# Attention on TensorE: a step's projections and norm sums moved ahead of its turnings and output products

## The chip, the cores and the metric

One core of a Trainium2 chip runs the whole program. The metric is the device time of one execution in microseconds. TensorE (PE) multiplies matrices, ScalarE (ACT), VectorE (DVE) and GpSimd (POOL) work on elements, and SyncE (SP) mostly issues transfers. Each engine carries out its own list of instructions in the order in which the program wrote it, and waits on semaphores for the others.

## The reference, cut to what matters

The model is an encoder of two layers with two inputs of 512 tokens, each behind 16 shared meta tokens, so 2 sequences of 528 rows. Layer 0 mixes by attention and layer 1 by a state-space scan, and a feed-forward of width 2816 follows each. The change lies in the attention of layer 0 (16 heads of 96 query and key columns, 64 value columns):

```python
q = (rmsnorm(c_q, q_norm) @ w_q_up).reshape(b, L, MLA_HEADS, QK_HEAD_DIM)
kv = (rmsnorm(c_kv, kv_norm) @ w_kv_up).reshape(b, L, MLA_HEADS, QK_NOPE_DIM + V_HEAD_DIM)
...
q = rmsnorm(q, q_head_norm)
k = rmsnorm(k, k_head_norm)
...
s = jnp.einsum('bqhd,bkhd->bhqk', qb, k, preferred_element_type=jnp.float32) * scale
p = jax.nn.softmax(s, axis=-1)
return jnp.einsum('bhqk,bkhd->bqhd', p.astype(v.dtype), v)
```

All products are of float32 precision. The kernel splits each operand into a high part and a low part and adds three products (high by high, high by low, low by high).

## The kernel before, in words

The program runs stage by stage: input projections, the attention heads (here), the output projection, the first feed-forward, the scan layer, the second feed-forward, the final norm. The heads' loop lies between about 120 and 565 us of the span.

A head is worked off in ten steps (`PER_HEAD`), five windows of 106 query rows for each of the two sequences. Step n of head j has the running number t = 10j + n. On PE a step can issue four things, in this text called by letters:

- **S**, `scores(t)` (line 1682): 6 matmuls of 264 columns into one pair of banks. It waits for `nb_ready`, which DVE's `maximum` gives when it has read the scores of step t-1 out of the same banks.
- **T**, `turn_probs(t - 1)` (line 1701): 5 transposes of the probabilities of the step before. It waits for `p_full`, which ACT's exponential gives. T(n) in this text turns the probabilities of step n, so it is issued in step n+1.
- **O**, `outputs` (line 1712): 10 matmuls of a half sequence, four times a head. `half_turns` (line 424) puts them into steps 4, 7, 9 and 1 of the next head where the head makes keys, and 4, 6, 9 and 1 otherwise.
- **R**, work for the next head. Steps 0 and 1 project the queries of the first sequence in two parts of 10 and 8 matmuls, steps 2 and 3 those of the second; both sequences use the same two banks. Steps 4 and 5 sum the squares of the queries (`query_norms`, 5 narrow matmuls each). The rest depends on the kind of head.

There are four kinds of head. **Key heads** (j = 0, 2, 4 to 12) also project the keys of the next two heads in steps 6 and 8 (12 matmuls each, `project_k`) and sum half of the keys' squares in step 9 (`key_norms`). **Value heads** (j = 3, 7, 11) project values in steps 5 to 9 (`project_v`, 12 matmuls each). **Plain heads** (j = 1, 5, 9, 13) have no R in steps 6 to 9. Value and plain heads begin with the other half of `key_norms` in step 0 and have one transpose of key factors (`turn_factors`) ahead of the projection of step 2. Head 14 is like a plain head without these two, and head 15 has no R at all.

What orders the work is written out by hand: four loops over the heads and steps, for PE (line 1764), ACT (line 2559), DVE (line 3282) and POOL (line 1251). In step n they hold, in this order:

- ACT: `other_half` (copy of half an O of the step before, into OB); in steps 2 and 4 `take_q` (query projection out of the banks, into QS); in steps 7 and 9 of a key head `square_k` and, in step 7, `copy_k`; then `high_turned` (two copies of T(n-1) into PTH), `exponentials_of` (line 2524); then in steps 2 and 4 `square_q`, in step 3 or, where j is a multiple of 4, step 1 `high_values` (VH), in step 6 `high_q` (QHI).
- DVE: `take_v` in value heads; in step 3 `take_factors` or `take_sums`; in step 7 of a key head `take_k`; then `maximum` (line 3212), `low_turned` (two subtractions into PTLa and PTLb, line 3226), `add_outputs` for the O of the step before; then chains of short operations: `key_factors` in steps 0 and 1 of value and plain heads, `query_factors` in steps 6, 7, 8 (key and value heads) or 6, 8, 9.

A projection into the shared banks waits until what was there before has been taken:

```python
def wait_prep(*use):
    n = PREP[use] - (use[0] == "v" and use[2] > 0)
    if n:
        pe.wait_ge(prep_taken, n)
```

So the projection of step 2 waits for `take_q` of the first sequence. `query_norms` waits for `q_squared`, `turn_factors` for `ks_ready` (end of DVE's `key_factors`), and `key_norms` in step 9 for `qs_ready`, the end of DVE's last `query_factors` of that head, which stands in step 8.

Of the kernel before, what the change touches and what calls it, by code (L numbers as in the profile page):

```python
# [373 lines left out]
def key_start(w):  # L374
    return w // KB * L + min(w % KB * CW, L - CW)
# [43 lines left out]
def makes_keys(j):  # L419

    return j % 2 == 0 and j + 2 < HEADS


def half_turns(x):

    return (4, 7 if makes_keys(x) else 6, 9, 11)


def half_at_turn(t, late=0):

    t -= late
    for x in (t // PER_HEAD - 1, t // PER_HEAD):
        if 0 <= x < HEADS and t - x * PER_HEAD in half_turns(x):
            return (x, *HALF_ORDER[half_turns(x).index(t - x * PER_HEAD)])
    return None


def half_number(x, s, h):

    return 4 * x + 2 * s + h  # L440
# [7 lines left out]
def last_block(x, s, h):  # L448

    return x * PER_HEAD + s * KB + (KB - 1 if h else KB // 2)  # L450
# [16 lines left out]
def encoder(nc, tensors):  # L467
# [50 lines left out]
    def mask(k, n=1):  # L518
        return const[:, C_MASK + k:C_MASK + k + n]
# [925 lines left out]
    def _(pe):  # L1445
# [3 lines left out]
        def mm(out, lhsT, rhs, start=True, stop=True):  # L1449
            ins = pe.matmul(out, lhsT, rhs, start=start, stop=stop, skip_group_check=True)  # L1450
            if now["release"] is not None:

                ins.then_inc(w_free[now["release"]], c.adds(w_free[now["release"]]))
                now["release"] = None
            return ins
# [72 lines left out]
        def sums_by_part(bank, k, src, rhs, w0=0, w1=KW):  # L1528

            n = rhs.shape[1]  # L1530
            for w in range(w0, w1):
                ins = mm(PS[0:CW, bank, k * KW:(k + n) * KW].rearrange("p (k w) -> p k w", w=KW)[:, :, w],
                         src[:, key_start(w):key_start(w) + CW], rhs)
            return ins
# [25 lines left out]
        def wait_stats(*use):  # L1560

            if STATS[use]:
                pe.wait_ge(stats_taken, STATS[use])
# [16 lines left out]
        def project_k(p, s, bank=A_PREP):  # L1580

            now["slot"] = unit_qk(p) % 2
            if s == 0 and p % 2:
                pe.wait_ge(wk_low, p // 2 + 1)
            elif s == 0:
                pe.wait_ge(w_full[now["slot"]], c.want(w_full[now["slot"]]))
            if p:
                wait_prep("k", p, s)
            project(pair(bank), s, range(2 * KQ, 2 * KQ + KKV), range(KQ, KQ + KKV)).then_inc(prep_full, 1)

        def project_q(x, s, part, bank=A_PREP):

            now["slot"] = unit_qk(x // 2) % 2
            of = range(x % 2 * KQ, x % 2 * KQ + KQ)
            if part == 0:
                if x % 4 == 2 and s == 0:
                    pe.wait_ge(w_full[now["slot"]], c.want(w_full[now["slot"]]))
                if x:
                    wait_prep("q", x, s)
                project(pair(bank), s, of, range(KQ), 0, Q_FIRST)  # L1600
                return
            project(pair(bank), s, of, range(KQ), Q_FIRST).then_inc(prep_full, 1)
            if x % 2 and s:
                now["release"] = now["slot"]
# [32 lines left out]
        def turn_factors(p):  # L1637

            pe.wait_ge(ks_ready, p + 1)
            wait_stats("t", p)  # L1640
            pe.transpose(PS[0:2 * KW, A_STAT, 0:CW], KS[:].rearrange("p h w -> p (h w)"), ident[0:CW, 0:CW])\
                .then_inc(stats_full, 1)

        def key_norms(p, half):

            pe.wait_ge(k_squared, NSEQ * p + half + 1)
            if half == 0:
                wait_stats("k", p)
                if p:
                    pe.wait_ge(qs_ready, 2 * p)  # L1650
            ins = sums_by_part(A_STAT, 0, SQ, mask(M_KE, 2), half * KB, (half + 1) * KB)
            if half:
                ins.then_inc(stats_full, 1)

        def query_norms(x, half):

            pe.wait_ge(q_squared, NSEQ * x + half + 1)
            if half == 0:
                wait_stats("q", x)
            ins = sums_by_part(A_STAT, 0, SQ, mask((M_QE, M_QO)[x % 2]), half * KB, (half + 1) * KB)  # L1660
            if half:
                ins.then_inc(stats_full, 1)

        def turn_sums(p):

            pe.wait_ge(rinv_ready, p + 1)
            wait_stats("s", p)
            pe.transpose(PS[0:2 * KW, A_STAT, 0:CW], SINV.rearrange("p e w -> p (e w)"), ident[0:CW, 0:CW])\
                .then_inc(stats_full, 1)
# [12 lines left out]
        def scores(t):  # L1682

            x, n = divmod(t, PER_HEAD)
            if t:
                pe.wait_ge(nb_ready, t - (score_bank(t) != score_bank(t - 1)))
            if (x, n) == (HEADS - 1, 1):
                pe.wait_ge(prep_taken, len(PREP))
            elif spare_banks(x) and n == 6:
                pe.wait_ge(prep_taken, PREP["q", x + 1, 1] + 1)  # L1690
            if n == 0:
                for ready in (k_hi, k_lo, q_hi, q_lo):
                    pe.wait_ge(ready, x + 1)
            at, s = key_start(n), n // KB
            for i, (Q, K) in enumerate(((QHI, KHI), (QHI, KLO), (QLO, KHI))):
                for h in range(2):
                    ins = mm(PS[0:CW, score_bank(t) + h, 0:QHALF], Q[x % 2][:, at:at + CW],
                             K[x % 2][:, s * L + h * QHALF:s * L + (h + 1) * QHALF], start=(i == 0), stop=(i == 2))
            ins.then_inc(sc_full, 1)

        def turn_probs(t):

            pe.wait_ge(p_full, t + 1)
            for b in range(KB):
                if t and b in (0, TURN_FIRST):
                    pe.wait_ge(pt_low, 2 * t - (b == 0))
                ins = pe.transpose(PS[0:CW, A_TURN + b // TURN_FIRST, b % TURN_FIRST * CW:(b % TURN_FIRST + 1) * CW],  # L1707
                                   PR[t % 2][:, key_start(b):key_start(b) + CW], ident[0:CW, 0:CW])
                if b in (TURN_FIRST - 1, KB - 1):
                    ins.then_inc(pt_full, 1)  # L1710

        def outputs(x, s, h):

            pe.wait_ge(pt_high, 2 * last_block(x, s, h) + 2)
            pe.wait_ge(pt_low, 2 * last_block(x, s, h) + 2)
            pe.wait_ge(v_lo, x + 1)
            if (x, s, h) != (0, 0, 0):
                pe.wait_ge(o_evicted, half_number(x, s, h))
            of = slice(h * QHALF, (h + 1) * QHALF)
            for b in range(KB):  # L1720
                low = PTL[b // TURN_FIRST][:, b % TURN_FIRST, of]
                for i, probs in enumerate((PTH[:, b, of], low)):
                    ins = mm(PS[:, A_OUT, 0:QHALF], VH[x % 2][:, s * KB + b, :], probs,
                             start=(b == 0 and i == 0), stop=(b == KB - 1 and i == 1))
            ins.then_inc(ov_full, 1)
# [38 lines left out]
        for j in range(HEADS):  # L1764
            nxt = j + 1
            for n in range(PER_HEAD):
                t = j * PER_HEAD + n
                scores(t)
                if t >= 1:
                    turn_probs(t - 1)  # L1770
                if half_at_turn(t):
                    outputs(*half_at_turn(t))
                if nxt < HEADS:
                    if nxt % 2 == 0 and n == 2:
                        turn_factors(nxt // 2)
                    if nxt % 2 and j and n == 2:
                        turn_sums(j // 2 - 1)
                    if n == 0 and nxt % 2 == 0:
                        key_norms(nxt // 2, 1)
                    if n < 4:  # L1780
                        project_q(nxt, n // 2, n % 2)
                    elif n < 6:
                        query_norms(nxt, n - 4)
                    if nxt % 4 == 0 and n >= 5:
                        project_v(nxt // 4, n - 5, A_PREP + (n - 5) % 2)
                    if makes_keys(j):
                        if n in (6, 8):
                            project_k((nxt + 1) // 2, n // 2 - 3)
                        if n == 9:
                            key_norms((nxt + 1) // 2, 0)  # L1790
        t = HEADS * PER_HEAD
        turn_probs(t - 1)
        pe.wait_ge(stats_taken, len(STATS))
# [2437 lines left out]
```

## Time and profile before

| | us |
|---|---|
| median of 3 runs | 2972.36 (2971.68 to 2973.81) |
| profiled execution, its time | 2968.89 |
| profiled execution, its span | 2967.1 |
| PE busy | 2892.1 (97%) |
| DVE busy | 1881.7 (63%) |
| ACT busy | 1181.0 (40%) |
| POOL busy | 1768.1 (60%) |

PE is busy nearly everywhere, and the chain that ended last is 77% PE. The mean granted clock of TensorE was 0.993 of full speed. A time is read against its own kind: spans and rows are of the profiled execution, which was 3.5 us below the median of the timed runs.

### The profile page before, as it was taken

To read this page: it belongs to the slowest core of one execution; us is meant where nothing else is said; L and a number is where in the kernel's file an instruction comes from. 1 tells how busy PE (TensorE), PEld (TensorE's weight loads), DVE (VectorE), ACT (ScalarE), POOL (GpSimd) and SP (SyncE) were. 2 spreads that over 40 slices of the span, in tenths; PEclk is the share of its full clock that TensorE was granted. 3 is DMA by queue.
4 is the path that set the end of the run, shared out by engine and by line. 5 is a ranking of instruction groups with operands and counts; after the bars stand their busy time and mean duration, and the time that the engine had idled before them with its cause. 6 is when DMAs were issued, how large, how long until landed. Compare 5 with 4: busy or idle time off the path is not lost.

```text
span 2967.1 us, 47774 instructions
## 1 busy us (share of the span) xinstructions
PE 2892.1 (97%) x18181; PEld 2609.0 (88%) x18181; DVE 1881.7 (63%) x2920; ACT 1181.0 (40%) x2060; POOL 1768.1 (60%) x1126
## 2 busy tenths in 40 slices
PE   8999999999999999999999999899999999999998
PEld 8999999899999999999999988577777788888776
DVE  6677777655443447766988832687878744446666
ACT  4577777523333335542211121323233433334552
POOL 4446546545777677764434444576773677777674
PEclk9999999999999999999999999999999999999998
DMA  3011010211222235431433323323223233325442
GB/s 131 26 51 36 31 49 31 102 43 60 100 98 94 99 105 196 135 112 50 139 96 111 113 100 123 119 96 126 96 96 127 67 101 106 106 100 174 156 129 84
DMA packets 200167, 290.44 MB, mean 98 GB/s; under 512 B 17159, under 2 KB 109319, under 8 KB 199943
## 3 DMA queue, kind: packets, MB, share of 16 engines
q1 hardware_dynamic: 160338, 240.07, 24.7%
q10 hardware_dynamic: 39605, 47.34, 4.8%
q8 instruction: 146, 2.39, 0.3%
q14 instruction: 78, 0.64, 0.1%
HBM read 212.43 MB, written 74.92 MB: 97 GB/s over the span
## 4 chain that ended last, share of the span: by engine, by line
PE 77%; DVE 6%; POOL 6%; issue 5%; ACT 2%; DMA 2%; SPq 1%; POOLq 0%; DVEq 0%; ACTq 0%
PE PS L1450 74%; PE PS L1707 2%; DMA Wraw<-in_w 2%; POOL Wlo L1286 1%; POOL Wlo L1346 1%; ACT PR L2530 1%; ACT PTH L2520 1%; PE PS L2071 1%; SPq L993 1%; POOL SQ L1391 1%; POOL RMS L1356 0%; DVE GD L3851 0%; POOL Wraw L1304 0%; POOL Wraw L1302 0%; PE PS L2223 0%
## 5 line engine op out<-in xcount | busy, mean ns | idle before, releaser
L1450 PE MATMUL PS<-Uhi,Whi 128*128 128x352 f32 (+2 forms) x2028 | 513.5, 329 | 15.7 <-DVE Ulo L3003 13.8
L1450 PE MATMUL PS<-Uhi,Wlo 128*128 128x352 f32 (+2 forms) x2028 | 509.0, 327 | 0.0
L1450 PE MATMUL PS<-Ulo,Whi 128*128 128x352 f32 (+2 forms) x2028 | 507.6, 326 | 0.0
L1286 POOL TENSOR_TENSOR Wlo<-Wraw,Whi 128x512 fp32r<-128x512 f32 x242 | 330.2, 1368 | 134.1 <-ACT Whi L2646 130.5
L1151 POOL TENSOR_TENSOR Whi<-Wraw,const 128x1024 fp32r<-128x1024 f32 x64 | 159.6, 2494 | 418.9 <-PE PS L1450 403.9
L1450 PEld LDWEIGHTS PS<-Uhi,Whi 128*128 128x128 f32 x2028 | 341.9, 190 | 38.1 <-issue 15.5
L1450 PEld LDWEIGHTS PS<-Uhi,Wlo 128*128 128x128 f32 x2028 | 345.2, 189 | 19.5
L1450 PEld LDWEIGHTS PS<-Ulo,Whi 128*128 128x128 f32 x2028 | 343.6, 189 | 20.0
L2646 ACT ACTIVATE Whi<-Wraw 128x512 fp32r<-128x512 f32 x242 | 151.1, 628 | 330.0 <-POOL Wraw L1304 137.4
L1450 PE MATMUL PS<-T,Whi 128*128 128x264 f32 (+1 forms) x1328 | 218.9, 288 | 2.0 <-DVE H L3535 1.9
L1450 PEld LDWEIGHTS PS<-T,Whi 128*128 128x128 f32 x1328 | 186.3, 188 | 3.0 <-DVE H L3535 2.3
L3722 DVE SCALAR_TENSOR_TENSOR YC<-XC,cols,YC 128x1052 f32<-128x1052 f32 (+1 forms) x96 | 180.7, 1882 | 3.4
L1154 POOL TENSOR_TENSOR Wlo<-Wraw,Whi 128x1024 fp32r<-128x1024 f32 x64 | 176.4, 2757 | 5.0
L3222 DVE TENSOR_SCALAR_CACHE_REDUCE PR<-PS,TOK 106x528 f32<-106x528 f32 x160 | 122.7, 767 | 86.4 <-PE PS L1450 84.5
L2520 ACT ACTIVATE PTH<-PS 106x318 fp32r<-106x318 f32 (+1 forms) x320 | 107.7, 390 | 94.5 <-PE PS L1707 94.2
L1450 PE MATMUL PS<-T,Wlo 128*128 128x264 f32 (+1 forms) x664 | 135.7, 288 | 0.0
L1450 PE MATMUL PS<-Uhi,OPS 128*128 128x264 f32 (+1 forms) x552 | 126.0, 322 | 1.3 <-DVE H L3535 0.8
L3535 DVE TENSOR_TENSOR H<-H,PS 128x528 f32<-128x528 f32 x140 | 98.2, 701 | 45.5 <-PE PS L1450 43.9
L3554 DVE TENSOR_TENSOR H<-H,PS 128x512 f32<-128x512 f32 x140 | 94.4, 685 | 49.2 <-PE PS L1450 48.9
L1450 PE MATMUL PS<-YThi,Whi 128*128 128x512 f32 x256 | 121.2, 473 | 0.6
L2530 ACT ACTIVATE PR<-PR,MX 106x528 f32<-106x528 f32 x160 | 118.5, 740 | 6.7 <-DVE PR L3222 6.7
L1707 PE MATMUL PS<-const,PR 106*106 106x106 f32 x800 | 100.1, 255 | 13.2 <-ACT PR L2530 13.1
(448 smaller groups left out, 7270.2 us busy)
## 6 DMA issues: line engine op xcount, KB each, us to landing
Wraw<-in_w SPq DMA_DIRECT2D x192, 256.0 KB, 2.9
Wraw<-in_w SPq DMA_DIRECT2D x91, 512.0 KB, 3.9
Wraw<-in_w SPq DMA_DIRECT2D x168, 128.0 KB, 2.6
xt<-XTT ACTq DMA_DIRECT2D x20, 640.0 KB, 5.6
opd<-HID SPq DMA_DIRECT2D x40, 264.0 KB, 3.4
T<-opd SPq DMA_DIRECT2D x18, 528.0 KB, 4.3
Ulo<-opd SPq DMA_DIRECT2D x17, 528.0 KB, 5.1
Ulo<-opd SPq DMA_DIRECT2D x17, 512.0 KB, 5.6
```

The source lines that it names most:

```text
L1151: pool.tensor_tensor(Whi[s][:], Wraw[s][:], ones.unsqueeze(1).broadcast_to([P, BLK, P]), ALU.mult)\
L1154: pool.tensor_tensor(Wlo[s][:], Wraw[s][:], Whi[s][:].bitcast(F32), ALU.subtract)\
L1286: pool.tensor_tensor(f.oplo[j % SLOTS], FIRST_S2 if (p, k) == (0, 6) else f.factors[k], f.ophi[j % SLOTS].bitcast(F32), ALU.subtract).then ...
L1450: ins = pe.matmul(out, lhsT, rhs, start=start, stop=stop, skip_group_check=True)
L1707: ins = pe.transpose(PS[0:CW, A_TURN + b // TURN_FIRST, b % TURN_FIRST * CW:(b % TURN_FIRST + 1) * CW], PR[t % 2][:, key_start(b):key_star ...
L2520: act.activation(PTH[:, k0:k1, key_start(n) + dup:key_start(n) + CW], PS[0:CW, A_TURN + b, 0:(k1 - k0) * CW].rearrange("p (b q) -> p b q", ...
L2530: act.activation(PR[t % 2][:], PR[t % 2][:], ACT.Exp, bias=MX[:, t % RING:t % RING + 1], scale=-1.0, accum_out=TOK[:, sums_slot(x), w:w + ...
L2646: act.activation(f.ophi[j % SLOTS], FIRST_S2 if (p, k) == (0, 6) else f.factors[k], ACT.Copy)\
L3222: vec.tensor_scalar(PR[t % 2][:].rearrange("p (h n) -> p h n", h=2), PS[0:CW, score_bank(t):score_bank(t) + 2, 0:QHALF], TOK[:, K_QS + x % ...
L3535: vec.tensor_tensor(h, h, f.down_bank(k, x), ALU.add).then_inc(f.added.sem, 1)
L3554: vec.tensor_tensor(h, h, f.down_bank(k, x), ALU.add).then_inc(f.added.sem, 1)
L3722: ins = vec.scalar_tensor_tensor(y_[:, :, to], x[:, :, of], taps[:, tap:tap + 1], y_[:, :, to], ALU.mult, ALU.add)
```

## The change

In every step of every head, R now stands between S and T; O comes last. A step read S, T, O, R and now reads S, R, T, O. Nothing is added or removed, and the orders of ACT, DVE, POOL and SP stay word for word what they were.

```diff
--- before.py
+++ after.py
@@ -1766,10 +1766,6 @@
             for n in range(PER_HEAD):
                 t = j * PER_HEAD + n
                 scores(t)
-                if t >= 1:
-                    turn_probs(t - 1)
-                if half_at_turn(t):
-                    outputs(*half_at_turn(t))
                 if nxt < HEADS:
                     if nxt % 2 == 0 and n == 2:
                         turn_factors(nxt // 2)
@@ -1788,6 +1784,10 @@
                             project_k((nxt + 1) // 2, n // 2 - 3)
                         if n == 9:
                             key_norms((nxt + 1) // 2, 0)
+                if t >= 1:
+                    turn_probs(t - 1)
+                if half_at_turn(t):
+                    outputs(*half_at_turn(t))
         t = HEADS * PER_HEAD
         turn_probs(t - 1)
         pe.wait_ge(stats_taken, len(STATS))
```

Three places of PE's list show it. PR are probabilities (T), Chi and Clo the projections' right-hand sides (R), KHI and QHI the scores (S), PTH and VH the outputs (O), SQ the norm sums; in brackets are the semaphores waited on. First, step 6 of a key head and the start of step 7. Before:

```order
L1707 MATMUL PS<-const,PR 106x106 [waits pt_low,p_full]
L1707 MATMUL PS<-const,PR 106x106 x2
L1707 MATMUL PS<-const,PR 106x106 [waits pt_low]
L1707 MATMUL PS<-const,PR 106x106
L1450 MATMUL PS<-Chi,Whi 128x264 [waits kr_taken,prep_taken,wk_low]
L1450 MATMUL PS<-Chi,Whi 128x264
L1450 MATMUL PS<-Clo,Whi 128x264 x2
L1450 MATMUL PS<-Chi,Wlo 128x264 x2
L1450 MATMUL PS<-Chi,Whi 128x264 x2
L1450 MATMUL PS<-Clo,Whi 128x264 x2
L1450 MATMUL PS<-Chi,Wlo 128x264 x2
L1450 MATMUL PS<-KHI,QHI 106x264 [waits nb_ready]
```

and now:

```order
L1450 MATMUL PS<-Chi,Whi 128x264 [waits kr_taken,prep_taken,wk_low]
L1450 MATMUL PS<-Chi,Whi 128x264
L1450 MATMUL PS<-Clo,Whi 128x264 x2
L1450 MATMUL PS<-Chi,Wlo 128x264 x2
L1450 MATMUL PS<-Chi,Whi 128x264 x2
L1450 MATMUL PS<-Clo,Whi 128x264 x2
L1450 MATMUL PS<-Chi,Wlo 128x264 x2
L1707 MATMUL PS<-const,PR 106x106 [waits pt_low,p_full]
L1707 MATMUL PS<-const,PR 106x106 x2
L1707 MATMUL PS<-const,PR 106x106 [waits pt_low]
L1707 MATMUL PS<-const,PR 106x106
L1450 MATMUL PS<-KHI,QHI 106x264 [waits nb_ready]
```

T(5) moved behind the whole key projection, and T(6), next after the scores that follow, no longer has the projection ahead of it. Second, step 9 of a key head, before (from the last of T on):

```order
L1450 MATMUL PS<-PTH,VH 128x264 [waits out_pool,o_evicted,pt_low,pt_high]
L1450 MATMUL PS<-PTLa,VH 128x264
L1450 MATMUL PS<-PTH,VH 128x264
L1450 MATMUL PS<-PTLa,VH 128x264
L1450 MATMUL PS<-PTH,VH 128x264
L1450 MATMUL PS<-PTLa,VH 128x264
L1450 MATMUL PS<-PTH,VH 128x264
L1450 MATMUL PS<-PTLb,VH 128x264
L1450 MATMUL PS<-PTH,VH 128x264
L1450 MATMUL PS<-PTLb,VH 128x264
L1450 MATMUL PS<-const,SQ 106x2 [waits qs_ready,stats_taken,k_squared]
L1450 MATMUL PS<-const,SQ 106x2 x4
```

and now (from the scores of step 9 on):

```order
L1450 MATMUL PS<-KHI,QHI 106x264 [waits nb_ready]
L1450 MATMUL PS<-KHI,QHI 106x264
L1450 MATMUL PS<-KLO,QHI 106x264 x2
L1450 MATMUL PS<-KHI,QLO 106x264 x2
L1450 MATMUL PS<-const,SQ 106x2 [waits qs_ready,stats_taken,k_squared]
L1450 MATMUL PS<-const,SQ 106x2 x4
L1707 MATMUL PS<-const,PR 106x106 [waits pt_low,p_full]
L1707 MATMUL PS<-const,PR 106x106 x2
L1707 MATMUL PS<-const,PR 106x106 [waits pt_low]
L1707 MATMUL PS<-const,PR 106x106
```

The key norm sums, with their wait for `qs_ready`, moved from behind T(8) and the outputs to right behind the scores. Third, step 2 of a plain or value head, before:

```order
L1450 MATMUL PS<-KHI,QHI 106x264 [waits nb_ready]
L1450 MATMUL PS<-KHI,QHI 106x264
L1450 MATMUL PS<-KLO,QHI 106x264 x2
L1450 MATMUL PS<-KHI,QLO 106x264 x2
L1707 MATMUL PS<-const,PR 106x106 [waits pt_low,p_full]
L1707 MATMUL PS<-const,PR 106x106 x2
L1707 MATMUL PS<-const,PR 106x106 [waits pt_low]
L1707 MATMUL PS<-const,PR 106x106
L1641 MATMUL PS<-const,KS 20x106 [waits stats_taken,ks_ready]
L1450 MATMUL PS<-Chi,Whi 128x264 [waits kr_taken,prep_taken]
```

and now:

```order
L1450 MATMUL PS<-KHI,QHI 106x264 [waits nb_ready]
L1450 MATMUL PS<-KHI,QHI 106x264
L1450 MATMUL PS<-KLO,QHI 106x264 x2
L1450 MATMUL PS<-KHI,QLO 106x264 x2
L1641 MATMUL PS<-const,KS 20x106 [waits stats_taken,ks_ready]
L1450 MATMUL PS<-Chi,Whi 128x264 [waits kr_taken,prep_taken]
```

The transpose of the key factors, with its wait for `ks_ready`, and the projection, with its wait for `prep_taken`, stand directly behind the scores.

## Rows read from the trace of the kernel before

**Rows 1.** Windows, columns in the first line: head 4.

```profile
core 0: us, PE busy (x) PEld busy (x) DVE busy (x) ACT busy (x) POOL busy (x), PEclk, DMA share, GB/s
232.08:260.03 27.95, 27.40 (x244) 27.05 (x242) 21.15 (x62) 22.66 (x56) 17.27 (x9) 1.00 0.05 13
```

**Rows 2.** Waits of PE, 120 to 570 us: total us, times, longest us.

```profile
PE PS L1707 <- ACT PR L2530: 13.1, 16, 1.2
PE PS L1450 <- DVE PR L3222: 3.8, 7, 0.6
```

**Rows 3.** Timeline of PE: steps 8 and 9 of head 4, end of head 5.

```profile
start us, us, engine line op out<-in xcount [idle before <-releaser]
253.89 0.48 PE L1450 MATMUL PS<-KHI,QHI 128*106 128x264 f32 x2 [0.55 <-DVE PR L3222]
...
256.73 0.41 PE L1450 MATMUL PS<-KHI,QHI 128*106 128x264 f32 x2
...
257.46 0.62 PE L1707 MATMUL PS<-const,PR 106*106 106x106 f32 x5
257.86 0.37 PE L1450 MATMUL PS<-PTH,VH 106*128 106x264 f32 x1
...
259.16 1.01 PE L1450 MATMUL PS<-const,SQ 128*106 128x2 f32 x10
...
282.50 0.67 PE L1707 MATMUL PS<-const,PR 106*106 106x106 f32 x5 [0.92 <-ACT PR L2530]
...
284.50 0.66 PE L1707 MATMUL PS<-const,PR 106*106 106x106 f32 x5 [0.60 <-ACT PR L2530]
```

**Rows 4.** Timeline of ACT: head 4 (steps 1, 2, 4, 6, 7), end of head 5.

```profile
237.00 0.74 ACT L2500 ACTIVATE VH<-V 106x640 fp32r<-106x640 f32 x1
237.76 0.38 ACT L2540 ACTIVATE OB<-PS 64x264 f32<-64x264 f32 x1
238.17 0.62 ACT L2469 ACTIVATE QS<-PS 128x528 f32<-128x528 f32 x1
...
244.03 0.68 ACT L2520 ACTIVATE PTH<-PS 106x318 fp32r<-106x318 f32 x2
...
249.86 0.74 ACT L2530 ACTIVATE PR<-PR,MX 106x528 f32<-106x528 f32 x1
...
250.58 1.08 ACT L2482 ACTIVATE QHI<-QS 128x1056 fp32r<-128x1056 f32 x1
251.56 0.61 ACT L2454 ACTIVATE SQ<-PS 128x528 f32<-128x528 f32 x1
...
283.02 0.68 ACT L2520 ACTIVATE PTH<-PS 106x318 fp32r<-106x318 f32 x2 [0.57 <-PE PS L1707]
283.62 0.73 ACT L2530 ACTIVATE PR<-PR,MX 106x528 f32<-106x528 f32 x1
```

**Rows 5.** Timeline of DVE: value head 3, head 4, and head 5 from 265.85.

```profile
229.09 0.69 DVE L3119 TENSOR_TENSOR V<-PS,TOK 106x512 f32<-106x512 f32 x1
...
244.51 0.49 DVE L3233 TENSOR_TENSOR PTLa<-PS,PTH 106x318 fp32r<-106x318 f32 x1 [0.19 <-ACT PTH L2520]
244.91 0.37 DVE L3233 TENSOR_TENSOR PTLb<-PS,PTH 106x212 fp32r<-106x212 f32 x1
...
252.25 0.77 DVE L3110 TENSOR_SCALAR KR<-PS,cols 64x528 f32<-64x528 f32 x1 [0.59 <-ACT SQ L2454]
253.06 0.77 DVE L3222 TENSOR_SCALAR_CACHE_REDUCE PR<-PS,TOK 106x528 f32<-106x528 f32 x1
...
256.43 0.41 DVE L3244 TENSOR_TENSOR H<-PS,OB 64x264 f32<-64x264 f32 x1
256.77 0.16 DVE L3137 TENSOR_TENSOR PS<-PS,TOK 106x10 f32<-106x10 f32 x1
...
265.85 0.18 DVE L3137 TENSOR_TENSOR PS<-PS,TOK 106x20 f32<-106x20 f32 x1
...
269.58 0.25 DVE L3189 COPY KFT<-PS 20x106 f32<-20x106 f32 x1
```

**Rows 6.** Windows: one stretch of 5 us behind the attention.

```profile
675.00:680.00 5.00, 5.00 (x34) 5.00 (x33) 2.43 (x8) 0.00 (x0) 3.69 (x2) 0.80 0.07 5
```

**Rows 7.** Timeline of PE at the start of that stretch.

```profile
675.82 1.48 PE L1450 MATMUL PS<-const,SS 128*128 128x1 f32 x12
```

## The prediction

> **What bounds the kernel now.** I read the waits of PE first. Between 120 and 570 us PE stood for only 13.1 us before turnings (T), for ACT's exponential, and for 3.8 us before scores (S), for DVE's maximum; these are 16 and 7 waits [rows 2]. The window of head 4 shows the same: PE busy 27.40 of 27.95 us, DVE 21.15, ACT 22.66 [rows 1]. So PE is the bound, and ACT and DVE have a fifth to a quarter of a head to spare. The most that any new order could win is what PE idles. The reader then goes to the timelines for one thing: how long it takes from an act of PE through ACT and DVE until PE may go on, and how much work PE has in its list between the two.
>
> **PE's pieces.** From rows 3: S 0.73 us (256.73 to 257.46), T 0.39 to 0.40 (257.46 to 257.86), O 1.30 (257.86 to 259.16). S is six matmuls, so two of 264 columns take 0.245; the query projection is then 1.22 (10 matmuls, even steps) or 0.98 (8, odd steps), and keys about 1.47 (12) and values about 1.41 (12 of 256 columns), all estimates from S. What follows a T directly is about 0.08 longer, so I put 0.81 for an S there. A norm sum takes 0.87 (259.16 to the head's end at 260.03) [rows 1, 3].
>
> **The ways through the other engines.** In rows 3 and 4, T starts at 282.50, its copies on ACT at 283.02 (+0.52), the exponential at 283.62 (+0.60), the next T at 284.50 (+0.88). T to T over ACT therefore takes 1.92 to 2.00 us; I use 0.48 + 0.56 + 0.88 = 1.92, since without a wait the starts lie closer. On DVE the subtractions start 0.48 behind the copies (244.03 to 244.51) [rows 4, 5], and the pair takes 0.69 (0.40 to the second, 0.37 for it less an overlap of about 0.08). So a T holds DVE's list up to 0.48 + 0.48 + 0.69 = 1.65 us after its start. A maximum lets the next S start 0.83 later (253.06 to 253.89) [rows 3, 5].
>
> **The change part by part.** No instruction is added, so every term is a wait. The gain first: the 3.8 us before S fall in step 8 of the seven key heads, and I subtract them (0.54 each). Of the 13.1 us nearly all lie where no R stands (steps 8 and 9 of plain heads, head 15), where the order does not change; they stay.
>
> *(a) Step 7 of key heads, step 6 of plain heads and of head 14.* The head-of-list work between T(n-2) and T(n-1) was R of the step before plus S; it now is S plus R of the step itself, and here that R is empty. PE comes after 0.39 + 0.81 = 1.20 us, ACT needs 1.92. A wait of 0.72, 12 times: 8.6 us.
>
> *(b) Step 8 of key heads.* S waits for the maximum of step 7, ahead of which DVE has `take_k`, which needs ACT's `square_k`, which stands behind the exponential of step 6 and `high_q`. From T(5): 1.04 to the exponential, 0.72 to QHI (249.86 to 250.58), 0.98 to the square (251.56), 0.69 to KR on DVE (252.25), 0.81 to the maximum (253.06), 0.83 to S [rows 3 to 5]: 5.07. T(5) used to be issued before the key projection and is now behind it. PE needs 0.39 + 0.81 + 0.72 (wait a) + 0.44 + 1.30 = 3.66. A wait of 1.41, 7 times: 9.9 us.
>
> *(c) Step 9 of key heads.* The key norms wait for the end of the last query chain on DVE. From T(7): 1.65, then `add_outputs` 0.34 (256.43 to 256.77), then the chain's three short operations, 0.2 apart, about 0.62, and 0.05 to PE [rows 5]: 2.66. Ahead of the norms PE now has T and S, 1.20, where before it had the key projection, S, T and O, 4.4 us (253.89 to 259.16 less an S) [rows 3]. A wait of 1.46, 7 times: 10.2 us. Queued behind it are the norms, T(8) and O.
>
> *(d) Step 2 of the eight even heads.* The projection waits for `take_q`. ACT starts OB about 0.23 behind O's end (an estimate from T's start to the copies, 0.52, less the first transposes), takes 0.41 (237.76 to 238.17), then QS 0.62 [rows 4] and 0.04 to PE: 1.30, against 0.73 for S. A wait of 0.57. In heads 4, 8 and 12 `high_values` (0.76, 237.00 to 237.76) stands ahead of OB and delays it by about 0.55. Head 0 has no O in step 1: from T(0), 0.48 + 0.56 + 0.72 + 0.66 = 2.42 against 1.20, a wait of 1.2. Sum: 7 x 0.57 + 3 x 0.55 + 1.2 = 6.8 us.
>
> *(e) Steps 0 to 2 of plain and value heads (7).* DVE's list reads, behind T(9) in step 0: subtractions (1.65), `add_outputs` (0.37), six short operations of the key chain at 0.21 (1.27; the first of the second part is at 265.85 [rows 5]), maximum. It starts 3.29 after T(9), so S of step 2 may start at 4.12; PE is there after 0.39 + 0.81 + 0.98 + 0.39 + 1.30 = 3.87: a wait of 0.25. Then 0.72 for the maximum, 0.69 and 1.27 for subtractions and second part, so `ks_ready` comes 2.73 after that maximum began, 1.90 after S could start. The transpose behind S comes after 0.79. A wait of 1.11. `take_q` is hidden under it. Sum 7 x 1.36 = 9.5 us.
>
> *(f) Step 4 of heads 1 to 14.* S waits for the maximum of step 3, ahead of which stand, from T(1): 1.65, 0.37, and the short copy of factors or sums (0.25 [rows 5]); with 0.83 that is 3.11. PE needs 0.39 + 0.81 + 0.98 + 0.39 = 2.57. A wait of 0.54, 14 times: 7.6 us.
>
> *(g) Steps 8 and 9 of value heads (3).* From T(6): 1.65, 0.37 for `add_outputs`, 0.62 for a query chain, 0.61 for V (row 229.09 [rows 5]), 0.83: 4.08 against T 0.39, S 0.81, R 1.41, T 0.39 = 3.00. With the step before, 1.15 each: 3.4 us.
>
> *(h) Small ones.* In step 5 `square_q` ends 0.05 after PE is there (15 times, 0.7 us). In head 14 ACT's list is full from step 5 on and gets 0.3 us behind: 0.3.
>
> Sum: 8.6 + 9.9 + 10.2 + 6.8 + 9.5 + 7.6 + 3.4 + 1.0 - 3.8 = 53.2 us. Steps with R of their own (1, 3, 5) give more cover than before, but had no wait. DMAs keep their places in every queue, and POOL's inputs, `square_q` and `take_factors`, come later by what the head grows by before them, so its work moves along.
>
> The profiled execution took 2968.89 us, with its span of 2967.1; 2968.9 + 53.2 = 3022.1. It was 3.5 us under the median, 2972.36, from which I forecast **3025.5 us**.
>
> **Bounds.** Each wait is a difference of two paths of 1.2 to 5 us. If each of the some 80 is 0.2 us too long by my reading, the sum is 37; if as much too short, 69. That gives 3009 to 3042 for this case.
>
> **Rivals.**
>
> *1. The later turnings bring cover, and the other waits don't appear: not slower.* The mechanism would be that each T with an R before it finds its exponential ready, as all but 16 now do, and that step 8's S loses its 0.54. It decides if ACT and DVE reach `take_q`, the key chain and `qs_ready` before PE does. For it speaks the spare fifth of both engines; against it that their lists put these behind the copies and subtractions of a T which PE now issues last in the step. It gives 2972.4 - 3.8 = 2968.6, or up to 2961 if a part of the 13.1 goes too.
>
> *2. Only T waits.* PE waits for the exponential where R is empty, (a), and before step 8's S, (b), but (c) to (g), whose semaphores the trace never shows to be waited for, are shorter than I read. 8.6 + 9.9 - 3.8 = 14.7: 2987.
>
> *3. The clock falls too.* In the stretch from 675 us the granted clock was 0.80 on average over 5 us, a mix of full speed and half (2.4 and 1.2 GHz) [rows 6]; before it fell PE had done twelve one-column matmuls [rows 7], as norms are. At 0.80 a stretch of 5 us gives away 1.0 us, and with its tail perhaps 1.7. In step 9 of a key head 1.46 us of waiting will stand right at five narrow matmuls, and steps 7 and 8 wait as well. One or two falls in each of seven key heads would add 7 or 14 x 1.7 = 12 or 24 us: 3037 to 3049. Against it: norms stand next to T already in every head and the clock was 1.00 over head 4 [rows 1].
> The Trainium skill ("TensorE: Matmul & The Clock Gate", "A second HAM failure mode: psum-queue depth-cycling") says that short idles between groups of matmuls can be enough to make the clock swing between its two levels. By that rule the change costs more than its waits; by the trace, where head 4 with its wait of 0.55 us and three groups of norms kept a clock of 1.00, it does not.
>
> *4. Nothing happens*, since PE's order does not decide: 2972. The three places of the order speak against it.
>
> **How the numbers follow.** Forecast 75%, rival 1 4%, rival 2 8%, rival 3 10%, rival 4 3%. What this kernel's measurement can tell from no change is about 0.2%, 6 us. Faster: half of rival 1, 2%. Same: the other half and rival 4, 5%. Slower: 93%. The range takes in the bounds of the forecast and the near half of rival 3, and leaves out rivals 1, 2 and 4 and the far half of 3, 20% together: 3001 to 3046.
>
> **What would show it.** In the waits of PE between 120 and 620 us the total rises from about 19 to about 70 us. S waits for DVE (line 3222) in step 4 of each head and step 8 of key heads, (b) and (f); the norm sums of step 9 wait for DVE's chain (line 3176), (c); the transpose of line 1641 waits for line 3160, (e); a projection waits for ACT's line 2469, (d); T waits for line 2530 some 12 times more, (a). DVE and ACT keep their busy times. A key head grows from 28.0 to about 32 us, a value head by 3, a plain head by 2.6. Without waits at (c) and (e) the forecast is wrong; with a granted clock under 0.98 in the heads, rival 3 has come.

## The result and the profile after

The changed kernel took 3033.4 us (median of 4 runs, 3030.65 to 3034.82) against 2972.4 before (four runs as well): 61.0 us more, a ratio of 1.0203 with a 95% interval of 1.0190 to 1.0216. A second set of runs of the same kernel (e8 below) gave 1.0203 again, 1.0188 to 1.0219. Its profiled execution took 3034.8 us with a span of 3033.0, 65.9 more than before's span.

The waits of PE in the changed kernel, 120 to 640 us (total us, times, longest), answer to [rows 2]:

```profile
PE PS L1707 <- ACT PR L2530: 19.4, 28, 1.2
PE PS L1450 <- DVE PR L3222: 16.7, 24, 1.3
PE PS L1450 <- DVE TOK L3176: 9.4, 7, 1.3
PE PS L1641 <- DVE KS L3160: 6.2, 7, 0.9
PE PS L1450 <- ACT QS L2469: 4.9, 8, 1.1
```

Where two kinds of wait stood there are now five, and a single one of 0.2 us for line 2475. Those for lines 3176, 3160 and 2469 were never seen before: the norm sums of step 9, the transpose of key factors and the projection of step 2. The numbers 7, 7 and 8 are the key heads, the plain and value heads, and the even heads. Waits for the exponential rose from 16 to 28, by the 12 that term (a) names. The letters (a) to (h) are the terms of the prediction.

The timeline of PE in the changed kernel, steps 6 to 9 of head 4 and the start of head 5 (start, us, what, idle before), answers to [rows 3]:

```profile
271.20 0.62 PE L1707 MATMUL PS<-const,PR 106*106 106x106 f32 x5
...
273.12 0.66 PE L1707 MATMUL PS<-const,PR 106*106 106x106 f32 x5 [0.56 <-ACT PR L2530]
...
276.27 0.48 PE L1450 MATMUL PS<-KHI,QHI 128*106 128x264 f32 x2 [1.26 <-DVE PR L3222]
...
278.94 0.47 PE L1450 MATMUL PS<-KHI,QHI 128*106 128x264 f32 x2
...
281.24 1.06 PE L1450 MATMUL PS<-const,SQ 128*106 128x2 f32 x10 [1.34 <-DVE TOK L3176]
282.17 0.91 PE L1707 MATMUL PS<-const,PR 106*106 106x106 f32 x5
282.76 0.57 PE L1450 MATMUL PS<-PTH,VH 106*128 106x264 f32 x1
...
285.11 0.64 PE L1450 MATMUL PS<-KHI,QHI 128*106 128x264 f32 x2
```

T(5) at 271.20 and T(6) at 273.12 stand 1.92 apart, which is the way through ACT. S of step 8 stood 1.26 us, the norms of step 9 for 1.34. What follows the norms shows the second loss: T took 0.59 to the next start instead of 0.39, and O from 282.76 to 285.11, 2.35 instead of 1.30. The clock had fallen, as the window says (columns as in [rows 1], granted clock third from the end):

```profile
282.00:286.00 4.00, 4.00 (x24) 4.00 (x24) 1.55 (x3) 2.38 (x6) 0.00 (x0) 0.57 0.47 131
```

The best measure of what the order costs is the time from one S to the next, since it holds a wait and what the wait does to the first matmuls behind it. These are the durations of steps 0 to 9, worked out from the starts of S in the timelines (a wait before S thus counts in the step that it ends):

| head | kernel | steps 0 to 9, us | head |
|---|---|---|---|
| 2 (key) | before | 2.48 3.40 2.51 2.18 3.30 2.13 2.76 3.10 2.84 3.30 | 28.00 |
| 2 | after | 2.41 3.48 2.98 2.95 3.40 2.12 2.64 4.67 2.66 4.96 | 32.27 |
| 5 (plain) | before | 3.43 3.42 2.52 2.19 3.29 2.12 2.50 1.13 2.31 3.93 | 26.84 |
| 5 | after | 3.61 3.69 3.64 2.56 3.40 2.12 3.28 1.12 2.34 3.76 | 29.52 |
| 3 (value) | before | 3.44 3.41 2.52 2.19 3.29 3.61 3.85 2.60 2.60 3.83 | 31.34 |
| 3 | after | 3.30 3.69 3.66 2.57 3.41 3.58 3.90 2.61 3.81 3.94 | 34.47 |

The growth of step 7 of a key head is (a) and (b), of step 9 (c), of step 2 (d) or (e), of step 3 (f), of step 6 of a plain head (a), of step 8 of a value head (g). Step 0 of head 5 after is lengthened by the clock's fall that began in head 4: in heads 1 and 9 it took 3.30.

**The ledger of the 65.9 us.** Heads 0 to 14 took 480.6 us from first S to first S of head 15, against 421.4: 59.2 more. Four falls of the clock lie in them. Their price I take from equal steps with and without one (4.15 against 2.66 in step 8 of head 0, 6.17 against 4.96 in step 9 of head 4 and 3.61 against 3.30 in the step after it, and so on): 5.9 us. The waits are then worth 53.3 us. Head 15 and its end were 0.6 shorter. The heads began 3.2 us later and the stages after them took 4.1 longer. Neither can be put down to the change: the profile of e8, the same program, began its heads at 119.99 (before: 119.36) and took 2405.0 us from the last S to the end (before: 2406.4, changed: 2410.5).

### The profile page after: what moved, and what is told of

Its sections match the earlier page's. It is cut to its first block, busy times and chain, and to the rows that moved or that the text cites. A ratio compares the mean times of both kernels' runs of the same rounds, so it can differ in the third digit from the quotient of the medians.

```text
span 3033.0 us, 47774 instructions
## 1 busy us (share of the span) xinstructions
PE 2918.4 (96%) x18181; PEld 2620.9 (86%) x18181; DVE 1884.3 (62%) x2920; ACT 1180.9 (39%) x2060; POOL 1766.3 (58%) x1126
## 4 chain that ended last, share of the span: by engine, by line
PE 75%; DVE 9%; POOL 5%; issue 5%; ACT 3%; DMA 2%; SPq 1%; POOLq 0%; DVEq 0%; ACTq 0%
PE PS L1450 72%; PE PS L1707 2%; DMA Wraw<-in_w 1%; ACT PTH L2520 1%; POOL Wlo L1286 1%; ACT PR L2530 1%; DVE PR L3222 1%; POOL Wlo L1346 1%; PE PS L2071 1%; DVE GD L3851 1%; POOL SQ L1391 0%; DVE PTLa L3233 0%; SPq L993 0%; POOL RMS L1356 0%; PE PS L2223 0%
## 5 line engine op out<-in xcount | busy, mean ns | idle before, releaser
L3233 DVE TENSOR_TENSOR PTLa<-PS,PTH 106x318 fp32r<-106x318 f32 (+1 forms) x160 | 78.0, 487 | 120.9 <-ACT PTH L2520 119.8
```

The lines of the kernel that those rows point to most:

```text
L3233: vec.tensor_tensor(PTL[b][:, :, at], PS[0:CW, A_TURN + b, 0:(k1 - k0) * CW].rearrange("p (b q) -> p b q", q=CW)[:, :, dup:], PTH[:, k0:k1 ...
```

## The experiments

What each run gave beside the kernel before on the same chip, with the growth of heads 0 to 14 in its profile and the falls of the clock within them:

| run | median us | ratio, 95% interval | heads 0 to 14, us over before | falls in the heads |
|---|---|---|---|---|
| changed | 3033.4 | 1.0203 (1.0190 to 1.0216) | +59.2 | 4 |
| e1_norms9_back | 3019.9 | 1.0166 (1.0149 to 1.0183) | +49.5 | 1 |
| e2_keys_back | 3009.2 | 1.0132 (1.0115 to 1.0149) | +40.0 | 1 |
| e3_outputs_last | 2972.1 | 1.0005 (0.9996 to 1.0015) | +1.2 | 0 |
| e4_steps0to3 | 3004.9 | 1.0120 (1.0103 to 1.0137) | +32.2 | 1 |
| e5_chain_first | 3014.7 | 1.0141 (1.0125 to 1.0156) | +46.6 | 3 |
| e6_high_q_later | 3032.2 | 1.0199 (1.0184 to 1.0215) | +62.7 | 6 |
| e7_before_high_q | 2970.4 | 0.9996 (0.9987 to 1.0005) | -1.9 | 1 |
| e8_after_again | 3031.9 | 1.0203 (1.0188 to 1.0219) | +65.3 | 4, two of them 11 us long |

The kernel before measured 2971.0 to 2971.1 in these sets, 1.3 to 1.4 us under the 2972.4 of the first set, so a difference between medians of two sets is good to no better than that. In e1, e2 and e4 the edit adds 19 lines, so that lines 2530, 3222, 3160 and 2469 are 2549, 3241, 3179 and 2488 there. The experiments follow in the order in which they settle the theory: first which half of the edit costs, then which term, then through which engine's list.

### e3: only the output products moved

```diff
-                if half_at_turn(t):
-                    outputs(*half_at_turn(t))
                 if nxt < HEADS:
 ...
+                if half_at_turn(t):
+                    outputs(*half_at_turn(t))
```

> The kernel before, but O stands behind R in every step (S, T, R, O); T stays behind S. Theory (the loss comes from T behind R): T(n) to T(n+1) has the same work between as before, the norms of step 9 have the key projection, S and T ahead of them (3.0 against 2.7), so no wait there. What is left is take_q: O of step 1 now ends directly before S of step 2, S and T give 1.13 against 1.30 and, in heads 4, 8 and 12, 1.85: 0.17 x 7 + 0.55 x 3 = 3 us. 2975 to 2977. Rival (output products last is what costs): most of the 61 us, over 3000.

1.0005 with an interval that holds 1; head 2 grew by 0.19 us. The waits of PE are those of before:

```profile
PE PS L1707 <- ACT PR L2530: 13.1, 16, 1.2
PE PS L1450 <- DVE PR L3222: 3.7, 7, 0.6
```

Output products last cost nothing that can be measured. So the loss comes from the turnings behind R, to the 3 us that this run can tell. The 3 us expected for `take_q` didn't come either: no row waits for line 2469, and step 2 grew by 0.06 to 0.09 us. The 0.55 that `high_values` was to add in heads 4, 8 and 12 had a reason against it: the same R that stands ahead of O holds O back, and in head 4 VH was written at 238.70 (237.96 and 0.74), while O ran until S of step 2 began at 238.89. OB followed at 239.09:

```profile
237.96 0.74 ACT L2500 ACTIVATE VH<-V 106x640 fp32r<-106x640 f32 x1
239.09 0.38 ACT L2540 ACTIVATE OB<-PS 64x264 f32<-64x264 f32 x1 [0.40 <-PE PS L1450]
```

### e4: only steps 0 to 3

```diff
+                ahead = n < 4
+                if ahead and nxt < HEADS:
 ...  (R)
                 if t >= 1:
                     turn_probs(t - 1)
                 if half_at_turn(t):
                     outputs(*half_at_turn(t))
-                if nxt < HEADS:
+                if not ahead and nxt < HEADS:
 ...  (R)
```

> The kernel before, but only in steps 0 to 3 of each head R stands ahead of T and O. Theory: terms (d), (e), (f) alone: 6.8 + 9.5 + 7.6 = 24 us by the sum; by the growth of steps 0 to 3 in the traces (head 2 +1.25, heads 4, 8 and 12 about +1.9, head 5 +1.94, head 3 +1.66, head 14 +1.15) 24 as well. 2996. Rival (the waits are coupled, so that those of steps 6 to 9 would appear or these vanish without the others): under 12 or over 36 us.

33.9 us by the medians, 32.2 by the heads, so 8 to 10 over the 24 expected. Steps 0 to 3 of heads 2, 5 and 3 grew by 1.25, 1.7 and 1.7 us, as in the changed kernel, and by 24.9 over heads 0 to 14. Of the other 7.3 step 4 holds 5.2: it went from 3.30 to 3.47 in key heads and 3.74 in the others, and 4.13 in head 0. The rest are small growths of steps 6 and 9 and one fall of the clock (299 us). Step 4 is the seam. T(2) comes late, behind the R of step 3, and T(3) early, ahead of the R of step 4, so only S lies between them. A mixed order has its own waits at each seam, and partial undoings don't simply add.

### e2: the key projections back behind T and O

The edit is that of e4 with `ahead = not (makes_keys(j) and n in (6, 8))`.

> The changed kernel, but the two key projections (steps 6 and 8 of key heads) stand behind T and O again, the norms of step 9 stay ahead. Theory: T(5) and T(7) come earlier by a projection, so terms (a) in key heads (0.72), (b) (1.41) and also (c) (1.46, since T(7) then has the projection between itself and the norms) vanish, and the old 0.54 before S of step 8 comes back: 7 x 3.05 = 21 us less than 3033.4, about 3012. Rival ((c) is there because the norms stand directly behind S, wherever T(7) is): (a) and (b) alone, 7 x 1.6 = 11 us, about 3022.

24.2 us less than the changed kernel, 22.9 when each is taken over the kernel before of its own set. That this lies near the 21 of the theory is in part luck, as the waits below show; what decides against the rival are the rows. The waits for line 3176 before the norms are gone though the norms still stand right behind S: step 9 of head 2 took 3.41 us, against 4.96. Step 7 is at 3.13, and S of step 8 waits 0.54 as before. PE in steps 5 to 9 of head 4:

```profile
263.01 0.66 PE L1707 MATMUL PS<-const,PR 106*106 106x106 f32 x5 [0.55 <-ACT PR L2549]
...
268.11 0.50 PE L1450 MATMUL PS<-KHI,QHI 128*106 128x264 f32 x2 [0.54 <-DVE PR L3241]
268.98 0.66 PE L1707 MATMUL PS<-const,PR 106*106 106x106 f32 x5
270.96 0.41 PE L1450 MATMUL PS<-KHI,QHI 128*106 128x264 f32 x2
271.72 1.07 PE L1450 MATMUL PS<-const,SQ 128*106 128x2 f32 x10
```

T(7) at 268.98 has the projection and S between itself and the norms at 271.72, 2.74 us, and that covers the 2.66 of DVE's way. The first row is the seam again: T(5) waits 0.55 because T(4) still is late, and step 6 of key heads took 3.49 to 3.52 us instead of 2.64, some 6 us over seven heads that the expectation had left out. So the waits of heads 0 to 14 fell from 53.3 to about 39.0 us (40.0 less 1.0 for its one fall of the clock), by some 14, where 21 were expected. The rest of the 22.9, some 9 us, is what the waits don't explain in the changed kernel (7.7 us, below); that it is the clock's is argued at the end.

### e1: the key norms of step 9 back behind O

The edit is that of e4 with `ahead = not (makes_keys(j) and n == 9)`.

> The changed kernel, but in step 9 of the seven key heads the key norms stand behind T(8) and O again. Theory (the norms' wait for the end of DVE's query chain is a term of its own, 1.46 us by the sum, 1.48 as step 9 of head 2 grew with its neighbour): 7 x 1.48 = 10.4 us less than the changed kernel's 3033.4, so about 3023; with the clock falls behind that wait (heads 4 and 12) gone too, 3 us less still, 3020. Rival (PE would only wait a step later for the same chain): no gain, 3033.

13.5 us less, so the norms' wait is a term of its own. But step 9 of head 2 fell only from 4.96 to 4.13 us, 0.83 and not 1.48, since another wait stood behind it: with the norms gone, T(8) has only S between itself and T(7) and waits for its exponential (35 such waits instead of 28).

```profile
PE PS L1707 <- ACT PR L2549: 23.4, 35, 1.2
PE PS L1450 <- DVE PR L3241: 16.7, 24, 1.3
```

Seven times 0.83 is 5.8 us. Over the kernel before of its own set this kernel is 12.1 us better than the changed one (48.9 against 61.0), so some 6 us are left. The changed kernel's median is 7.7 us more than its waits explain (61.0 less 53.3), and this one's 0.8 (48.9 less 48.1, which is 49.5 less 1.4 for its one fall). Within the heads its profile has one fall, at 588 us.

### e5: PE's order kept, DVE's chain ahead of its subtractions

```diff
                 maximum(t)
+                if makes_keys(j) and n == 8:
+                    query_factors(nxt, 2)
                 if t >= 1:
                     low_turned(t - 1)
 ...
-                    if n in factors_at:
+                    if n in factors_at and not (makes_keys(j) and n == 8):
```

> The changed kernel with PE's order untouched; on DVE, in step 8 of key heads, the end of the query chain stands ahead of the subtractions and add_outputs instead of behind them. Theory (term (c) is DVE's list: T(7), copies, subtractions 1.65, add_outputs 0.34, chain 0.62): the chain now needs nothing of T(7) and is done before PE reaches the norms, the wait of 1.34 before the norms goes, 7 x 1.48 = 10 us less than the changed kernel, and if the clock falls behind that wait go too, 13. Rival (the norms' place behind S, their wait for squares or the bank, costs it): no gain.

17.2 us less than the changed kernel measured beside it (e8), 18.7 less than in the first set, with PE's list untouched. This is the strongest evidence for the mechanism. In the changed kernel DVE in step 8 of head 4 reads:

```profile
279.49 0.49 DVE L3233 TENSOR_TENSOR PTLa<-PS,PTH 106x318 fp32r<-106x318 f32 x1 [1.29 <-ACT PTH L2520]
279.89 0.37 DVE L3233 TENSOR_TENSOR PTLb<-PS,PTH 106x212 fp32r<-106x212 f32 x1
280.18 0.41 DVE L3244 TENSOR_TENSOR H<-PS,OB 64x264 f32<-64x264 f32 x1
280.52 0.16 DVE L3137 TENSOR_TENSOR PS<-PS,TOK 106x10 f32<-106x10 f32 x1
280.71 0.18 DVE L3138 SCALAR_TENSOR_TENSOR PS<-PS,TOK 106x10 f32<-106x10 f32 x1
280.92 0.17 DVE L3176 SCALAR_TENSOR_TENSOR TOK<-PS,TOK 106x10 f32<-106x10 f32 x1
```

DVE idled 1.29 us for ACT's copies of a late T. Behind that wait its list held work (lines 3137, 3138 and 3176) which needed nothing of the copies and for which PE was waiting. In e5 the same step reads:

```profile
276.22 0.17 DVE L3137 TENSOR_TENSOR PS<-PS,TOK 106x10 f32<-106x10 f32 x1
276.43 0.17 DVE L3138 SCALAR_TENSOR_TENSOR PS<-PS,TOK 106x10 f32<-106x10 f32 x1
276.63 0.17 DVE L3176 SCALAR_TENSOR_TENSOR TOK<-PS,TOK 106x10 f32<-106x10 f32 x1
277.59 0.49 DVE L3233 TENSOR_TENSOR PTLa<-PS,PTH 106x318 fp32r<-106x318 f32 x1 [0.79 <-ACT PTH L2520]
```

The chain ends at 276.8, and the norms start at 277.83 without a wait. Step 9 of head 2 fell from 4.96 to 3.37: 1.59 us times 7 is 11.1. The measured 17.2 is more by 6.1, about the size of what the waits left over in the changed kernel. This profile still has three falls, in heads 0, 2 and 10, but it is of the slowest of the run's four executions (3021.1 us at a mean granted clock of 0.990; the others took 3011.0 to 3016.0 at 0.992 to 0.994).

### e6: high_q one step later, in the changed kernel

```diff
-                    if n == 6:
+                    if n == (7 if makes_keys(j) else 6):
                         high_q(nxt)
```

> The changed kernel with PE's order untouched; on ACT, in key heads, high_q (1.08 us, QHI) stands behind the exponential of step 7 instead of step 6. Theory (term (b) is the path exponential, high_q, square_k, take_k, maximum): the path is 0.98 shorter, the wait before S of step 8 falls from 1.25 to about 0.3, 7 x 0.98 = 6.9 us less than the changed kernel. Rival (S of step 8 is held by T(6), whose exponential comes late): no gain.

No gain that can be told: 3032.2 against 3031.9 for e8 beside it. The step that it aimed at did get shorter, 4.67 to 4.11 us, by 0.56 and not 0.98. DVE shows why:

```profile
274.21 0.17 DVE L3143 SCALAR_TENSOR_TENSOR TOK<-PS,TOK 106x10 f32<-106x10 f32 x1
274.42 0.77 DVE L3110 TENSOR_SCALAR KR<-PS,cols 64x528 f32<-64x528 f32 x1
275.23 0.77 DVE L3222 TENSOR_SCALAR_CACHE_REDUCE PR<-PS,TOK 106x528 f32<-106x528 f32 x1
```

KR now starts 0.21 behind the query chain's sixth operation, with no idle time: DVE's own list had become the later of two paths, which my expectation had left out. 7 x 0.56 = 3.9 us of waits less, and the median doesn't show them. The clock may hide them: it fell six times in the heads of this profile, and the four executions had a mean granted clock of 0.986 to 0.989, against 0.989 to 0.991 in e8. Why it fell more often here is not shown.

### e7: the same edit in the kernel before

> The kernel before with high_q behind the exponential of step 7 in key heads, nothing else. Theory: the seven waits of 0.54 before S of step 8 go, since their path gets 0.98 shorter: 3.8 us less than before, ratio 0.9987. Rival (ACT gets behind in step 8 instead, and T(7) waits): no change or up to 3 us more.

0.9996, interval 0.9987 to 1.0005: no difference that can be told. In the profile the seven waits before S of step 8 are gone (step 7 of head 2: 3.10 to 2.56), step 9 gave back 0.13, so 7 x 0.41 = 2.9 us of waits went. The interval reaches 0.0009, 2.7 us, to either side, so this is at the edge of what can be told. It is the only version here with a median under that of before, and not shown to be faster.

### e8: the changed kernel again

> The changed kernel once more, unedited, beside the others. If the four clock falls within its heads (about 1.7 us each) belong to the waits before the norms, they fall at the same steps again (heads 0, 4, 12). If they belong to the moment of the run, they fall elsewhere or in another number. Time 3030 to 3035.

The clock fell in heads 0, 4, 8 and 12. Windows of three of these:

```profile
280.00:284.00 4.00, 4.00 (x25) 4.00 (x23) 1.69 (x4) 2.37 (x6) 0.00 (x0) 0.57 0.42 111
409.00:420.00 11.00, 10.91 (x58) 10.94 (x59) 3.00 (x7) 2.84 (x8) 0.00 (x0) 0.53 0.22 63
542.00:553.00 11.00, 10.66 (x57) 10.70 (x57) 3.22 (x8) 2.48 (x8) 0.00 (x0) 0.54 0.17 44
```

Three of the heads are those of the first profile (0, 4, 12), whose fourth fall lay in head 14. But two falls lasted over 10 us (0.53 and 0.54 of full speed on average over 11 us), where all of the first were under 4, and heads 0 to 14 took 6.1 us more than there. So the same program pays different amounts for them, and neither of the two answers that were expected came whole. The mean granted clock of heads 0 to 14 was 0.99 in the first profile and 0.97 in this one:

```profile
119.99:606.65 486.66, 432.71 (x3579) 413.60 (x3578) 313.19 (x975) 314.16 (x787) 234.91 (x126) 0.97 0.10 31
```

## Why the prediction was right where it was, and where it wasn't

The direction, the mechanism and nearly all terms held: 53.2 us of waits were forecast and 53.3 found in the heads. That the sums meet so closely is in part luck, since errors of both signs cancelled: (a) and (b) were 2.2 us too large over the key heads, (c) 1.4 too small, and the time from S of step 4 to S of step 5 grew by 0.1 in each of 15 heads, 1.6 us that no term names. The forecast of 3025.5 was 7.9 us short of 3033.4. The step of it that failed is the clock's, and it accounts for most of that.

| term | forecast, us | growth in the profile, us |
|---|---|---|
| (a), (b) less 0.54, key heads | 1.59 each | 1.27 (steps 6 to 8 of head 2) |
| (c), step 9 of key heads | 1.46 each | 1.66 |
| (d), step 2: head 2, head 4 | 0.57, 1.12 | 0.47, 1.08 |
| (d), head 0 | 1.2 | 1.31 |
| (e), steps 0 to 2 of plain and value heads | 1.36 each | 1.27 (head 1), 1.28 (head 3), 1.57 (head 5, 0.31 of it the fall's) |
| (f), step 3: key heads, plain and value heads | 0.54 each | 0.77, 0.37 |
| (a), step 6 of plain heads | 0.72 | 0.78 |
| (g), value heads | 1.15 | 1.27 (steps 6 to 8) |
| (h), small ones | 1.0 in all | one wait, of 0.2, in head 0 |
| a key head, plain head, value head | 4.2 or 4.8, 2.7, 3.1 | 4.3 or 4.95, 2.4 (up to 2.9 with a fall), 3.1 |

- **(a)** stood: T to T is 1.92 us in the changed kernel too, and 12 more waits for the exponential came. (a) and (b) together were 0.3 us per key head too large, (c) 0.2 too small.
- **(c) and (e)**, called the points on which the forecast stands or falls, both appeared in the numbers of times that were named. e5 and e2 show (c)'s cause: DVE's list order, and what PE has between T(7) and the norms. In (e) the 0.25 for S of step 2 didn't come: all 24 waits for line 3222 stand elsewhere, and the growth is the wait of 0.89 before the transpose, with what it does behind it.
- **(f)** was right as a sum (forecast 7.6, found 7 x 0.77 + 7 x 0.37 = 8.0) and wrong in parts: I had given all heads the same wait.
- **The signal that was named wrongly** is the total of PE's idle rows. It was to rise by about 50 us, from 19 to 70, and rose by 39 (18.8 to 58.0). PE's busy time rose in its stead, from 2892.1 to 2918.4 us, with the same 18181 instructions. Part of this is the clock. Part is that a wait also lengthens what stands behind it in the record: the norms' row says 1.34 idle, and step 9 grew by 1.66.
- **The failed step is the choice to count nothing for the clock.** I gave rival 3 10% as a whole, on the ground that norms stand next to T in every head at a clock of 1.00 [rows 1]. Here the norms follow a stand of 1.34 us, which no row of before shows, and there falls came in both profiles of the program. Their price as I had it, 12 to 24 us, was too high for the medians (7.7 us that the waits don't explain) and near for one profile (e8, about 12). By the sign that was named for rival 3, a clock under 0.98 in the heads, it came in e8 (0.97) and not in the first profile (0.99). The granted clock of the timed executions gives an estimate of the same size. It was 0.989 to 0.990 in the changed kernel and 0.990 to 0.994 in the kernel before, 0.003 less on average, or some 10 of 3032 us; at the 1.5 us that the fall in head 4 cost for the 1.7 that it gave away, that is about 9 us. The sentence that speaks against my reading is the Trainium skill's, "TensorE: Matmul & The Clock Gate", section "A second HAM failure mode: psum-queue depth-cycling": short idles between groups of matmuls, where they are frequent enough, make the clock swing. The trace agrees, with a granted clock of 0.57 over 4 us after two idles of 1.26 and 1.34 us.
- **Rival 1** (cover): where a T had an R before it, its exponential was indeed ready, but PE met the other engines' lists first. **Rival 2** (only T waits) fell with lines 3176, 3160 and 2469. **Rival 4** fell.

**What stays open.** What makes the clock fall is not settled. For a link to the wait before the norms speaks the record of all timed executions. The twelve with that wait (changed, e8, e6) had a mean granted clock of 0.986 to 0.991; the sixteen without it (e1, e2, e4, e5) had 0.990 to 0.994, like the kernel before. By the medians, the three with it lie 7.7, 7.5 and 11.7 us over what their waits explain, and e1, e2, e4 and e5 0.8, -0.8, 2.4 and 1.3. In the profiles of the three, 10 of the 14 falls in the heads began in step 9 of a key head. Against it being that wait alone speak the others. Two in head 0 and all three of e5 came in step 8 with a wait of 1.24 or 1.25 before S. Two in head 14 and that of e1 came beside waits of 1.22 or 1.23 and 0.85 for the exponential. The single falls of e2, e4 and e7 stand at the end of plain heads, beside waits of 0.91 to 0.94 and of 0.59 or 0.60, which the kernel before has too (0.92 and 0.60). Here is e7 at the end of head 5 (two rows of PE's timeline and the window), where the kernel before kept a clock of 1.00:

```profile
282.51 0.67 PE L1707 MATMUL PS<-const,PR 106*106 106x106 f32 x5 [0.91 <-ACT PR L2530]
284.51 0.82 PE L1707 MATMUL PS<-const,PR 106*106 106x106 f32 x5 [0.60 <-ACT PR L2530]
284.00:289.00 5.00, 4.49 (x27) 4.50 (x28) 2.87 (x12) 2.26 (x8) 5.00 (x4) 0.66 0.05 20
```

So the same waits are followed by a fall in one execution and not in another. A run that fills the waits with matmuls would tell more; it wasn't tried.

## What to carry to other kernels

When one engine's list is re-ordered and the others' are not, look for the semaphores that it now meets earlier, and walk each back through the other engine's list to the nearest thing that the re-ordering made later. Here a spare fifth of ACT and DVE helped nothing, because most of what PE waited for stood behind the copies of a T that PE itself had put off. Work between a producer and its consumer is worth most where the way around is longest: behind T, the key projections covered the ways of (a), (b) and (c) in key heads, and ahead of T they opened all three. Count a wait by the time from one step's start to the next, not by the idle rows, and give the clock a price where TensorE begins to stand in many more places, here about 8 of 61 us.

## What the runs showed of the hardware that I had not expected

- A fall of TensorE's clock to 1.2 GHz came beside stands of 1.23 to 1.34 us in the changed kernel, and in e2, e4 and e7 beside stands of 0.91 to 0.94 and 0.59 or 0.60 us. Most falls lasted less than 4 us (0.57 granted over 282 to 286 us), two of e8's over 10 us (0.53 and 0.54 over 11 us). The kernel before, with stands of up to 1.22 us, shows none between 20 and 650 us of its profile. No length of stand found here separates the two.
- Half the clock costs less than half the time there: e8's head 8 grew by 1.6 us over the same head without a fall (34.53 against 32.90), and head 9 by 2.7 (31.97 against 29.24), together 4.4, for 11 us at 0.53, which give away 5.2. That PE would have waited anyway for a part of it is my reading.
- Falls at 112 to 118 us, ahead of all that was changed, stand in all the profiles but that of before. With one such fall the heads began 0.6 to 1.5 us later than before; in the three profiles with a second one near 88 us (changed, e5, e6), 3.0 to 3.2 later. They move a single profile's total without a cause in the edit.
